# A small gate projection inside a two-layer encoder kernel: from three-pass split matmuls on 68 rows to native fp32 matmuls in four column groups

### What does this kernel compute?

```python
# SEQ 256, D_MODEL 1024, 2 layers, all fp32
for l in range(DEPTH):
    x = x + 0.5 * swiglu(rms_norm(x, ffn1_norm[l]), ...)       # 1024 -> 2816 -> 1024
    h = rms_norm(x, mix_norm[l])                               # x * rsqrt(mean(x*x) + eps) * gain
    p = h @ w_in[l]                                            # 3076 columns, four of them a_f
    a_q, a_k, a_v, a_f, b_q, b_f, b_i, b_g, c_u = jnp.split(p, IN_SPLITS, axis=-1)
    # FoX attention, 4 heads: c = cumsum(log_sigmoid(a_f + bias)) over time,
    # score[t, s] = q.k * scale + c[t] - c[s], causal softmax
    o_a = fox_attention(q, k, v, a_f + fox_f_bias[l])
    o_b = ...   # HGRN2 recurrence on b_q, b_f, b_i, b_g
    o_c = ...   # S5 state-space block on c_u
    x = x + concat(o_a, o_b, o_c) @ w_out[l]
    x = x + 0.5 * swiglu(rms_norm(x, ffn2_norm[l]), ...)
```

### Which lines change?

The four gate columns are no longer split in halves. VectorE multiplies them with the gain of the norm into `forget_w`, eight tiles of 32 columns of which four are used and the rest are zero. TensorE multiplies each with the plain fp32 `x` tile; tile k goes to column group k mod 4, so 32 output rows of bank 7 each hold a partial sum of two tiles. ScalarE copies the 128 x 256 partial sums to SBUF, and after two tiles of `project(4)` TensorE adds the four groups with one fp32 matmul by a constant 128 x 68 matrix of zeros and ones, which puts the gates at rows 0 to 3 and 64 to 67 of the other half of bank 7. The diff (the declarations of semaphores are left out):

```diff
@@ -127,8 +127,7 @@
         h_lo = sb("h_lo", [P, KT, T], F32R)
         in_hi = [sb(f"in_hi{s}", [P, 512], F32R) for s in range(QUARTERS)]
         in_lo = [sb(f"in_lo{s}", [P, 512], F32R) for s in range(QUARTERS)]
-        forget_hi = sb("forget_hi", [P, KT * GATES], F32R)
-        forget_lo = sb("forget_lo", [P, KT * GATES], F32R)
+        forget_w = sb("forget_w", [P, KT * BLK])
         sq = sb("sq", [P, 4, T])
         sumsq = sb("sumsq", [P, T])
         ln_ms = sumsq
@@ -136,7 +135,7 @@
         rstd_tok = sb("rstd_tok", [P, 4])
         par = sb("par", [P, NPAR])
         g0 = sb("g0", [P, KT])
-        con = sb("con", [P, 5 * P + BLK + len(SCALARS)])
+        con = sb("con", [P, 5 * P + BLK + len(SCALARS) + GATES])
         mask = sb("mask", [P, len(SMALL) * BLK], U8)
         eps = sb("eps", [P, 1])
         cos = sb("cos", [P, S5_TILES, NC])
@@ -240,8 +239,10 @@
         def by_tile(columns):
             return columns.rearrange("p (k c) -> p k c", c=FOX_HEADS)
 
-        def at_rows(t, at):
-            return t[:, :].rearrange("p (k c) -> p k c", c=GATES)[:, :, at:at + FOX_HEADS]
+        def gate_columns(t):
+            return t[:, :].rearrange("p (k c) -> p k c", c=BLK)[:, :, 0:FOX_HEADS]
+
+        gate_rows = con[:, 5 * P + BLK + len(SCALARS):]
 
         def prm(name, a=0, n=None):
             at, size = COLS[name]
...
@@ -321,6 +321,8 @@
         frn_ready = sem("frn_ready")
         fln = sem("fln")
         fqk_ready = sem("fqk_ready")
+        af_parts = sem("af_parts")
+        af_copied = sem("af_copied")
         af_done = sem("af_done")
         af_abs = sem("af_abs")
         af_exp = sem("af_exp")
@@ -653,10 +655,6 @@
                     e.activation(s5s[:, 5, :], s5s[:, 3, :], ACT.Sin, scale=0.5).then_inc(s5_funs, 1)
                     e.activation(rows[:, 2, :], rows[:, 1, :], ACT.Sin).then_inc(row_funs, 1)
                     e.activation(rows[:, 3, :], rows[:, 1, :], ACT.Sin, scale=0.5).then_inc(row_funs, 1)
-                    e.wait_ge(rows_cleared, 2)
-                    for at in (0, 64):
-                        last = e.activation(at_rows(forget_hi, at), by_tile(prm("w_forget")), ACT.Copy)
-                    last.then_inc(forget_split, 1)
 
                 ffn_steps(l * 2, l * SPLIT_UNITS, l * VISITS, False, {1: step_sizes, 3: functions})
 
@@ -703,6 +701,8 @@
                 e.wait_ge(proj_dve, l * 9 + 3)
                 e.activation(key[:, :, :], bf[:, :, :], ACT.Sigmoid).then_inc(bf_sig, 1)
                 split_in(4)
+                e.wait_ge(af_parts, l + 1)
+                e.activation(sq[:, 0, :], bank(7)[:, 0:T], ACT.Copy).then_inc(af_copied, 1)
                 e.wait_ge(af_abs, l + 1)
                 e.activation(fl[:, 1, :], fl[:, 1, :], ACT.Exp, scale=-1.0).then_inc(af_exp, 1)
                 e.wait_ge(af_exp, l + 1)
@@ -1154,9 +1154,16 @@
 
                     pe.wait_ge(forget_ready, l + 1)
                     for k in range(KT):
-                        last = three(bank(7)[0:GATES, 0:T], forget_hi[:, k * GATES:(k + 1) * GATES], forget_lo[:, k * GATES:(k + 1) * GATES],
-                                     h_hi[:, k, :], h_lo[:, k, :], k == 0, k == KT - 1)
-                    last.then_inc(af_done, 1)
+                        g = k % NBLK
+                        last = pe.matmul(bank(7)[g * BLK:(g + 1) * BLK, 0:T], forget_w[:, k * BLK:(k + 1) * BLK], x[:, k, :],
+                                         start=k < NBLK, stop=k >= KT - NBLK, skip_group_check=True)
+                    last.then_inc(af_parts, 1)
+
+                def gate_sums():
+
+                    pe.wait_ge(af_copied, l + 1)
+                    pe.matmul(bank(7)[0:GATES, T:2 * T], gate_rows, sq[:, 0, :], start=True, stop=True,
+                              skip_group_check=True).then_inc(af_done, 1)
 
                 lag_matrix()
                 project(0)
@@ -1165,7 +1172,7 @@
                 project(2, {0: s5_input})
                 project(3)
                 forget()
-                project(4)
+                project(4, {2: gate_sums})
                 project(5, {2: s5_output})
                 project(6, {1: lambda: level(0), 3: lambda: level(1), 5: s5_glu})
                 project_tokens(7, {2: lambda: level(2), 6: lambda: level(3)})
@@ -1291,8 +1298,7 @@
                 v.tensor_tensor(sumsq[:, :], rows[:, 0, :], rows[:, 1, :], ALU.add).then_inc(sumsq_added, 7)
 
             v.memset(zero[:, :].bitcast(F32), 0.0).then_inc(zeros_set, 1)
-            v.memset(forget_hi[:, :].bitcast(F32), 0.0).then_inc(rows_cleared, 1)
-            v.memset(forget_lo[:, :].bitcast(F32), 0.0).then_inc(rows_cleared, 1)
+            v.memset(forget_w[:, :], 0.0).then_inc(rows_cleared, 1)
             for q in range(QUARTERS):
                 for m in (2 * q, 2 * q + 1):
                     rest_of_x(0, m, g0)
@@ -1396,11 +1402,10 @@
                     st.mark(v.tensor_tensor(coef[:, 1, :], tiny(10), tiny(9), ALU.mult))
                     st.wait()
                     v.tensor_scalar(coef[:, 2, :], coef[:, 1, :], -1.0, None, ALU.mult).then_inc(s5_coef, 1)
-                    v.wait_ge(forget_split, l + 1)
-                    for at in (0, 64):
-                        last = v.tensor_tensor(at_rows(forget_lo, at), by_tile(prm("w_forget")),
-                                               at_rows(forget_hi, at).bitcast(F32), ALU.subtract)
-                    last.then_inc(forget_ready, 1)
+                    v.wait_ge(rows_cleared, 1)
+                    v.tensor_tensor(gate_columns(forget_w), by_tile(prm("w_forget")),
+                                    prm("gain_mix").unsqueeze(2).broadcast_to([P, KT, FOX_HEADS]), ALU.mult
+                                    ).then_inc(forget_ready, 1)
 
                 ffn_steps(l * 2, l * SPLIT_UNITS, l * 3, False, {2: angles, 4: coefficients})
 
@@ -1537,7 +1542,7 @@
                 st.mark(v.tensor_scalar(key[:, :, :], bf[:, :, :], -1.0, 1.0, ALU.mult, ALU.add))
 
                 v.wait_ge(af_done, l + 1)
-                st.mark(v.tensor_tensor(fl[:, 0, :], bank(7)[0:GATES, 0:T], rstd[0:GATES, :], ALU.mult))
+                st.mark(v.tensor_tensor(fl[:, 0, :], bank(7)[0:GATES, T:2 * T], rstd[0:GATES, :], ALU.mult))
                 st.wait()
                 st.mark(v.tensor_scalar(fl[:, 0, :], fl[:, 0, :], prm("f_bias")[0:GATES, :], None, ALU.add))
                 st.wait()
@@ -1781,10 +1786,13 @@
 
 def _constants():
     i = np.arange(P)
+    gate_rows = np.zeros((P, GATES))
+    for j in range(FOX_HEADS):
+        gate_rows[j::BLK, j] = gate_rows[j::BLK, 64 + j] = 1.0
     causal = np.where(i[:, None] >= i[None, :], 0.0, -1e30)
     con = np.concatenate([np.eye(P), np.ones((P, P)), (i[:, None] // 64 == i[None, :] // 64),
                           np.zeros((P, P)), causal, i[:, None] % BLK == np.arange(BLK)[None, :],
-                          np.tile(np.array(SCALARS), (P, 1))], axis=1).astype(np.float32)
+                          np.tile(np.array(SCALARS), (P, 1)), gate_rows], axis=1).astype(np.float32)
     masks = []
     k, q = i[:, None] % BLK, np.arange(BLK)[None, :]
     for size in SMALL:
```

More of the change, by code:

```diff
@@ L266, in build @@
         rows_cleared = sem("rows_cleared")
-        forget_split = sem("forget_split")
         forget_ready = sem("forget_ready")
```

### What does the profiler show before the change?

The page is one execution under the profiler, slowest core; times in us unless marked ns, Lnnn a source line. Parts: engine busy times, 40 slices in busy tenths (PEclk is TensorE's granted clock), DMA queues, the critical chain, the costliest instruction groups (busy, mean ns, idle before and its releaser), DMA issues.

```text
span 1033.7 us, 22792 instructions
## 1 busy us (share of the span) xinstructions
PE 1026.7 (99%) x9726; PEld 1010.9 (98%) x9726; DVE 677.7 (66%) x853; ACT 523.8 (51%) x630; POOL 202.8 (20%) x291
## 2 busy tenths in 40 slices
PE   8999999999999999999999999999999999999998
PEld 8999999999899999999999999999998999999998
DVE  7666656788668655555566666667987667555554
ACT  5645434565577534343475454436456765434331
POOL 0000899800002000000020019995000020000000
PEclk9999999999999999999999999999999999999999
DMA  8745454434325464645555555453432265454541
GB/s 299 268 157 208 165 199 161 161 133 156 125 83 204 163 210 161 204 160 202 178 203 206 180 186 203 162 204 123 161 128 88 88 235 201 166 203 162 203 162 42
DMA packets 26820, 178.40 MB, mean 173 GB/s; under 512 B 3120, under 2 KB 4160, under 8 KB 5760
## 3 DMA queue, kind: packets, MB, share of 16 engines
q1 hardware_dynamic: 25632, 173.03, 47.2%
q10 hardware_dynamic: 1008, 4.05, 1.1%
q0 software_dynamic: 112, 0.37, 0.1%
HBM read 176.38 MB, written 1.05 MB: 172 GB/s over the span
## 4 chain that ended last, share of the span: by engine, by line
PE 95%; DVE 2%; DMA 2%; ACT 1%; issue 0%; SPq 0%; DVEq 0%; ACTq 0%
PE ps L815 30%; PE ps L816 29%; PE ps L817 29%; DMA raw<-stream 2%; PE ps L968 1%; PE ps L1021 1%; PE ps L1086 1%; DVE in_lo L1422 0%; PE ps L1082 0%; PE ps L1043 0%; ACT hi L575 0%; PE ps L1062 0%; PE ps L1031 0%; PE ps L1149 0%; PE ps L1050 0%
## 5 line engine op out<-in xcount | busy, mean ns | idle before, releaser
L1221 DVE TENSOR_TENSOR lo<-raw,hi 128x2048 fp32r<-128x2048 f32 x130 | 300.7, 2322 | 202.2 <-ACT hi L575 202.2
L815 PE MATMUL ps<-xg_hi,hi 128*128 128x256 f32 x1408 | 399.3, 284 | 1.1 <-DVE lo L1305 0.7
L817 PE MATMUL ps<-xg_hi,lo 128*128 128x256 f32 x1408 | 398.4, 283 | 0.0
L816 PE MATMUL ps<-xg_lo,hi 128*128 128x256 f32 x1408 | 398.4, 283 | 0.0
L575 ACT ACTIVATE hi<-raw 128x2048 fp32r<-128x2048 f32 x130 | 247.1, 1909 | 175.7 <-PE ps L817 169.9
L815 PEld LDWEIGHTS ps<-xg_hi,hi 128*128 128x128 f32 x1408 | 270.3, 192 | 1.8 <-issue 1.7
L816 PEld LDWEIGHTS ps<-xg_lo,hi 128*128 128x128 f32 x1408 | 270.3, 192 | 0.1
L817 PEld LDWEIGHTS ps<-xg_hi,lo 128*128 128x128 f32 x1408 | 270.3, 192 | 0.0
L815 PE MATMUL ps<-act_hi,hi 128*128 128x256 f32 x704 | 199.4, 283 | 0.8 <-DVE act_lo L1259 0.8
L816 PE MATMUL ps<-act_lo,hi 128*128 128x256 f32 x704 | 199.2, 283 | 0.0
L817 PE MATMUL ps<-act_hi,lo 128*128 128x256 f32 x704 | 199.2, 283 | 0.0
(11 more groups left out here) (320 smaller groups left out, 1354.0 us busy)
## 6 DMA issues: line engine op xcount, KB each, us to landing
raw<-stream SPq DMA_DIRECT2D x160, 1024.0 KB, 4.9
par<-params ACTq DMA_DIRECT2D x2, 1463.0 KB, 9.0
raw<-stream SPq DMA_DIRECT2D x8, 256.0 KB, 7.4
rows<-stream SPq DMA_DIRECT2D x2, 1024.0 KB, 7.0
x<-xT ACTq DMA_DIRECT2D x4, 256.0 KB, 6.7
out<-x SPq DMA_DIRECT2D x8, 128.0 KB, 2.0
con<-consts POOLq DMA_DIRECT2D x1, 337.5 KB, 6.3
mask<-masks POOLq DMA_DIRECT2D x1, 20.0 KB, 6.5
```

Of the source, the lines that this page charges most:

```text
L815: pe.matmul(acc, w_hi, a_hi, start=start, stop=False, skip_group_check=True)
L816: pe.matmul(acc, w_hi, a_lo, start=False, stop=False, skip_group_check=True)
L817: return pe.matmul(acc, w_lo, a_hi, start=False, stop=stop, skip_group_check=True)
L1221: v.tensor_tensor(lo[slot][:, :], raw[slot][:, :], hi[slot][:, :].bitcast(F32), ALU.subtract).then_inc(lo_written, 1)
```

### How long did it take before?

| what | before |
|---|---|
| median of 3 runs | 1035.27 us (1035.06 to 1035.53) |
| the profiled execution's own time | 1035.68 us |
| its span in the profile | 1033.7 us |
| PE busy | 1026.7 us, 99% of the span |
| PEld busy | 1010.9 us |
| DVE busy | 677.7 us, 66% |
| ACT busy | 523.8 us, 51% |
| chain that ended last | PE 95%, DVE 2%, DMA 2%, ACT 1% |
| granted TensorE clock | full in every slice |

### What happened to the run time?

New time over old: 0.9976, so close to no change.

The changed kernel takes 1032.84 us, the median of 10 runs (1032.55 to 1033.24), beside 1035.43 us of the kernel before, measured with it (1034.92 to 1036.12). The ratio is 0.9976 with a 95% interval of 0.9968 to 0.9985: about 2.6 us less, between 1.6 and 3.3. It was forecast at 1033.0 us. The profiled execution took a span of 1031.3 us, 2.4 us under the 1033.7 us of the kernel before.

The account below looks back on a forecast made before the run. TensorE, busy for 99% of the span, was taken to bound the kernel. Per layer 2.80 removed - 1.4 new work - 0.25 wait = 1.15 us saved, 2.3 us for both layers, giving 1033.0 us; range 1031.8 to 1034.9 us.

Parts of the forecast that it names:

- TensorE bounds the kernel, and what leaves its queue shortens the run: Between units 3 and 4 TensorE works without a gap, busy 99% of the span; VectorE and ScalarE operations lie beside it.
- most: Of the 2.3 us saved in both layers, most should reach the kernel's end, as VectorE idles later in the mixer.
- What is removed, 2.80 us a layer: The 24 gate matmuls between units 3 and 4 leave TensorE's queue: 231.88 - 229.08 = 2.80 us per layer.
- An fp32 matmul of 256 columns in a full array costs 0.43 us: Four on TensorE with full weights, and the switch back, cost 1.73 us, so 0.43 each; the sum matmul costs the same.
- A quarter of 0.43 us plus a little ... 0.95 us for eight: The eight gate matmuls run side by side in four column groups, 0.11 to 0.13 us each, 0.95 us in all.
- It waits some 0.2 to 0.3 us: At tile 2 of unit 4 TensorE waits 0.2 to 0.3 us for ScalarE's copy of the parts, done at 231.6.
- the 231.45 reckoned: TensorE reaches tile 2 of unit 4, where the sums stand, at about 229.08 + 0.95 + 12 x 0.118 = 231.45.
- 1.15 us a layer: Saving per layer at the gates: 2.80 removed, less 1.4 of new work and 0.25 of waiting.
- The way to no gain, groups that don't overlap on long streams, 1037.9 us: Eight gate matmuls take 3.4 us, 4.1 with sums and wait; kernel 2.6 us slower; chance of over 0.2% slower 0.07.

### Why was the prediction right in its sum and wrong in two terms?

**The main cause.** The change saves TensorE time because the eight fp32 matmuls stream in four column groups side by side; fp32 by itself is dearer than the three split passes. The stretch of gates fell from 2.80 to 1.63 us in each layer, 2.34 us in all, and the profiled span fell by 2.4 us. With the same eight matmuls sent to one column group their stretch was 3.76 us instead of 1.20 and the kernel took 1038.28 us; with plain fp32 matmuls on 68 columns, no groups and no sums, it was 3.44 us and the kernel took 1036.59 us. Both medians are above the 1035.4 to 1035.5 us of the kernel before, the second by a ratio of 1.0001 to 1.0021; the changed kernel takes 1032.84.

**TensorE bounds the kernel, and what leaves its queue shortens the run: held.** TensorE is busy for 99% of the span before and after. Matmuls late in the second layer and in the last FFN start 2.4 us earlier than before, the sum of the two local gains within rounding. So all of it reached the end, where the prediction had said most.

**What is removed, 2.80 us a layer: held**, as it was read from starts and not from the 0.28 us that each matmul is shown with.

**An fp32 matmul of 256 columns in a full array costs 0.43 us: held.** Eight of them with weights of 68 columns took 3.44 us, and the matmul of the sums 0.43.

**"A quarter of 0.43 us plus a little ... 0.95 us for eight": this step failed.** Measured: 1.20 us. The quarter itself, taken from 64-column matmuls in column groups, is right for 256 columns too, since issuing the eight matmuls twice adds 0.85 us, 0.106 each. The "little" was not a surcharge on each matmul but a fixed price of 0.34 us for going from full-array matmuls to the column groups and back: with the eight matmuls in two visits of four it was paid twice (0.77 and 0.76 us, 1.53 together). The prediction took the cost of a switch from fp32 matmuls with full weights, where there is none (four of them took 1.73 us, 0.43 each, with the switch). The trace of the kernel before has the right kind of neighbour, matmuls with 32-column weights inside the projection, but only their inner pace was read, not the gaps at both ends:

```profile
250.07 0.28 PE L817 MATMUL ps<-h_hi,in_lo 128*128 128x256 f32 x1
250.28 0.73 PE L1021 MATMUL ps<-qd,key 128*32 128x16 f32 x64
250.94 0.39 PE L815 MATMUL ps<-h_hi,in_hi 128*128 128x256 f32 x1
251.17 0.28 PE L816 MATMUL ps<-h_lo,in_hi 128*128 128x256 f32 x1
```

The gaps are 0.21 us in front and 0.23 behind, where 0.12 is the ordinary step: 0.20 us of the 0.34 could be read here. Most of the rest lies between the last records of the group and the first full matmul (0.33 us in the changed kernel, 229.88 to 230.21, where waves are some 0.22 apart). The Trainium skill, page "TensorEngine Tiling (Array Packing)", Key Properties, says that changing the tiling mode, not just the tile, drains TensorE. The traces fit it: 0.32 to 0.34 us for a round trip with 128-row weights of 32 columns, 0.34 with 32-row weights of 68 columns, and nothing with 128-row weights of 68 columns. The same page of the Trainium skill, Theoretical Speedup, puts the gain of a 32-wide dimension at up to 4x. Here the streams reach 4x (0.85 us where 3.44 is due in a row) and the stretch with its switch 3.1x (3.76 to 1.20).

**"It waits some 0.2 to 0.3 us" for ScalarE's copy: this step failed too, the other way.** No wait: the copy ended at 231.50 and TensorE came to the sums at 231.75. The copy took 0.35 us, not 0.4, and TensorE came 0.3 us later than the 231.45 reckoned, 0.25 us of it because the stretch ahead was longer. The two misses of 0.25 us cancel, and that is luck: 1.15 us a layer was forecast and 1.17 measured. The wait was also over-estimated by itself. The prediction's own times, 231.6 for the end of the copy and 231.45 for TensorE, leave 0.15 us and not 0.2 to 0.3; and had the groups cost 0.95 us, TensorE would have come at about 231.50, just as the copy ended.

**The way to no gain, groups that don't overlap on long streams, 1037.9 us: did not happen.** Forced by sending all matmuls to one group, the kernel took 1038.28 us, 2.8 us above the kernel before beside it, where 2.6 had been priced. Its gates and sums took 4.53 us a layer (3.76 and 0.77) where 4.1 was priced: two switches of 0.32 and 0.34 us more, and the wait of 0.25 us not there. By these stretches it should have ended 3.5 us above the kernel before. Its span was 2.7 us longer (1036.4 for 1033.7): the profiled execution was 0.4 us ahead already before the first gates (213.4 for 213.8), and the rest is open.

**What stays open.** The median fell by 2.6 us and the traces show 2.3 to 2.4; the interval of the ratio (1.6 to 3.3 us) covers both, and the rest was not pursued. The same matmul ahead of the first gates starts between 213.3 and 213.9 us in the profiled executions of these kernels, so spans compare to about half a microsecond and the stretches inside much more closely. Split float32r matmuls in four column groups, the fourth corner of the comparison, were not run, so nothing here says whether they would be cheaper than fp32 in groups.

### What carries over to other kernels?

When a product has few output columns and TensorE is the bound, spread its contraction tiles over the four column groups and add the groups with one more matmul; compare a quarter of what the fp32 matmuls take in a row, plus one switch and one full matmul, with what stands there now. Here that was 0.85 + 0.34 + 0.43 us against 2.80; with half as many tiles it would be an estimated 0.43 + 0.34 + 0.43 = 1.2 against 1.4, nearly nothing, as the last two terms don't shrink. Look at the gaps on both sides of a neighbour that uses the same array shape before pricing the switch (they showed 0.20 us of the 0.34 here), keep all matmuls of that shape in one visit, and put the matmul that needs another engine's copy far enough behind (here two tiles, 1.4 us) that the copy is done.

### What did the runs show of the hardware that was not expected?

- Leaving the full array for 32-column groups and coming back costs 0.32 to 0.34 us for each visit, whether it holds 4, 8 or 16 matmuls, and also if all of them use one group. A single matmul that reads 32 of the 128 rows pays the same: 0.77 us where the one on 128 rows takes 0.43.
- Sixteen records of eight fp32 matmuls, issued group after group, start in waves of four, 0.22 us apart. A single group starts a record every 0.22 us, so the two records of one matmul probably stand in different waves; the profile does not name the group of a record, so this is inferred.
- Eight more matmuls per layer brought a pause of 0.35 us, and a stretch longer by 0.64 us, in unchanged S5 matmuls 10 us later, in layer one alone. It is seen in one profiled execution; the trace puts it down to issue, and its cause was not tested.
